# Unread products of ones on TensorE ahead of the first latent product, and the first conditioning unit moved behind the latent unit

### What is the reference?

```python
def rmsnorm(x, g):
    xf = x.astype(jnp.float32)
    y = xf * lax.rsqrt(jnp.mean(xf * xf, axis=-1, keepdims=True) + EPS)
    return (y * g.astype(jnp.float32)).astype(x.dtype)

def hybrid_layer(x, norm_g, w_in, ...):
    h = rmsnorm(x, norm_g)
    proj = h @ w_in            # latent columns c_q, c_kv, k_pe first, then dq, dk, dv, ...
    ...

def second_block(x, c, ctx, c_ctx, w_ada, b_ada, ...):
    mod_x = (jax.nn.silu(c) @ w_ada[l] + b_ada[l])[:, None, :]      # the conditioning rows
    mod_c = (jax.nn.silu(c_ctx) @ w_ada[l] + b_ada[l])[None, None, :]
    ...
```

### What was edited?

Ten products of ones with ones, 128x128, go ahead of the sums, four behind them, and fifteen more behind the wait for the root. All write the tile `flip`, whose next use overwrites it. The first layer's first conditioning unit moves from ahead of the latent unit to behind its fourth quarter.

```diff
+            def warm(n):
+
+                for _ in range(n):
+                    pe.matmul(flip[:, 0:P], ones, ones, start=True, stop=True)
+
             pe.wait_ge(ones_ready, 1)
+            warm(10)
             sums(0, range(2))
             for l in range(LAYERS):
                 sums(l, range(2, 4))
                 if l == 0:
-                    pe.wait_ge(silu_ready, 1)
-                for k in range(ADA_HEAD[l]):
-                    ada_unit(l, k)
+                    warm(4)
+                    pe.wait_ge(rsx_ready, 1)
+                    warm(15)
+                else:
+                    for k in range(ADA_HEAD[l]):
+                        ada_unit(l, k)
                 for u in range(PREP):
                     if u in QUARTER:
                         for q in range(4):
                             quarter(l, u, q)
                             if (u, q) in TURN:
                                 turn(l, TURN[u, q])
+                        if l == 0 and u == 0:
+                            pe.wait_ge(silu_ready, 1)
+                            for k in range(ADA_HEAD[0]):
+                                ada_unit(0, k)
```

### What does the profiler show before the change?

One profiled execution on the slowest core, in us unless ns is written; L12 is line 12 of the kernel. 1 busy time (PEld: TensorE's weight loads), 2 busy tenths in 40 slices (PEclk: granted clock), 3 DMA queues, 4 the chain that ended last, 5 costly groups with the idle time before them and its releaser, 6 DMA issues.

```text
span 1902.5 us, 26833 instructions
## 1 busy us (share of the span) xinstructions
PE 1840.4 (97%) x10996; PEld 1199.4 (63%) x10996; DVE 706.9 (37%) x1310; ACT 580.4 (31%) x1047; POOL 561.6 (30%) x252
## 2 busy tenths in 40 slices
PE   7999999999999999999999999999999999999997
PEld 6879999987899999666763444343443444344344
DVE  4775463437664625674441212111211212112112
ACT  4555555445555554433320110010110111110011
POOL 5776786867777877010000000000000000000000
PEclk9999999999999999999999999999999999999999
DMA  8555533485443335515779999999999999999995
GB/s 315 182 197 177 174 137 134 167 295 199 155 175 136 133 134 198 211 49 194 304 301 391 427 429 429 429 428 429 428 429 405 429 428 429 428 428 428 428 427 232
DMA packets 112140, 563.43 MB, mean 296 GB/s; under 512 B 4880, under 2 KB 24464, under 8 KB 87216
## 3 DMA queue, kind: packets, MB, share of 16 engines
q1 hardware_dynamic: 112048, 562.11, 73.8%
HBM read 561.04 MB, written 1.05 MB: 295 GB/s over the span
## 4 chain that ended last, share of the span: by engine, by line
PE 70%; DMA 24%; DVE 4%; issue 1%; ACT 1%; SPq 1%; POOL 0%; DVEq 0%; ACTq 0%
DMA ring<-in_e_in_dram 23%; PE bank L2027 16%; PE score L1130 14%; PE bank L2017 11%; PE mixed L1176 6%; PE bank L1986 3%; PE bank L905 2%; PE bank L915 2%; PE bank L946 2%; PE score L1153 1%; PE bank L1199 1%; PE mixed L2111 1%; PE flip L2092 1%; PE flip L2052 1%; PE score L2078 1%; PE score L973 1%
## 5 line engine op out<-in xcount | busy, mean ns | idle before, releaser
L2442 POOL TENSOR_TENSOR w_lo<-ring,w_hi 128x1024 fp32r<-128x1024 f32 (+1 forms) x216 | 519.2, 2417 | 205.5 <-ACT w_hi L2307 205.2
L1130 PE MATMUL score<-ring,space 128*64 128x512 f32 x1984 | 445.5, 596 | 31.9 <-DMA ring<-in_e_in_dram 30.8
L1130 PEld LDWEIGHTS score<-ring,space 128*64 128x64 f32 x1984 | 140.6, 137 | 324.7 <-issue 254.6
L2307 ACT ACTIVATE w_hi<-ring 128x1024 fp32r<-128x1024 f32 (+1 forms) x216 | 226.3, 1049 | 193.6 <-PE bank L2027 82.1
L2027 PE MATMUL bank<-h_hi,w_hi 128*128 128x256 f32 x896 | 258.4, 288 | 0.1
L2027 PE MATMUL bank<-h_lo,w_hi 128*128 128x256 f32 x896 | 252.2, 281 | 0.0
L2027 PE MATMUL bank<-h_hi,w_lo 128*128 128x256 f32 x896 | 251.0, 280 | 0.0
L1176 PE MATMUL mixed<-ring,space 128*64 128x512 f32 x1024 | 229.1, 600 | 0.0
L1437 ACT ACTIVATE space<-space 128x512 f32<-128x512 f32 x32 | 20.2, 631 | 683.1 <-DVE space L1779 683.1
L1779 DVE TENSOR_SCALAR space<-score 128x512 f32<-128x512 f32 x32 | 22.2, 693 | 403.4 <-PE score L1130 403.4
L2027 PEld LDWEIGHTS bank<-h_hi,w_hi 128*128 128x128 f32 x896 | 168.4, 188 | 2.5 <-issue 2.0
(11 more groups left out here) (385 smaller groups left out, 2346.6 us busy)
## 6 DMA issues: line engine op xcount, KB each, us to landing
ring<-in_e_in_dram SPq DMA_DIRECT2D x123, 2048.0 KB, 23.8
ring<-in_e_out_dram SPq DMA_DIRECT2D x64, 2048.0 KB, 21.9
ring<-in_w_in_dram SPq DMA_DIRECT2D x42, 2048.0 KB, 7.8
ring<-in_w_ada_dram SPq DMA_DIRECT2D x12, 1024.0 KB, 5.2
ring<-in_w_o_dram SPq DMA_DIRECT2D x6, 2048.0 KB, 7.8
ring<-in_w_qkv_dram SPq DMA_DIRECT2D x4, 2048.0 KB, 8.9
ring<-in_w_ada_dram SPq DMA_DIRECT2D x4, 2048.0 KB, 8.8
ring<-in_w_out_a_dram SPq DMA_DIRECT2D x2, 2048.0 KB, 8.4
```

The source lines that it names most:

```text
L1130: ins = pe.matmul(score[HALF * blk:HALF * blk + HALF, which * W:(which + 1) * W], xs[:, 2 * j + r, HALF * hh:HALF * hh + HALF], wk[:, blk ...
L2307: act.activation(split_part(w_hi, k), raw_part(l, k), ACT.Copy).then_inc(hi_done, 1)
L2442: pool.tensor_tensor(split_part(w_lo, k), raw_part(l, k), split_part(w_hi, k), ALU.subtract).then_inc(lo_done, 1)
```

### What were the times without the change?

| what | before |
|---|---|
| timed runs | 1898.16, 1905.2, 1904.44 us |
| median | 1904.44 us |
| profiled execution: its span, the time it has of its own | 1902.5 us |
| TensorE matmul busy | 1840.4 us (97%) |
| VectorE, ScalarE, GpSimd busy | 706.9, 580.4, 561.6 us |
| chain that ended last | PE 70%, DMA 24%, DVE 4% |

### What did the forecast say?

The vector engine was taken to set the pace until 22.27 us, TensorE from 22.40 on. The terms -0.6 + 1.0 + 2.0 were summed to about +2 us; the forecast was no change, 1905.5 us, range 1899 to 1910.

### Faster or slower?

About level: a run takes 0.21% more time than it did.

The changed kernel takes 1907.34 us (median of 22 runs, 1902.46 to 1911.1), the kernel before 1904.13 us (median of 22, 1897.41 to 1906.96). The ratio is 1.0021 with a 95% interval of 1.0015 to 1.0028: 2.9 to 5.3 us slower, under a third of a per cent. The profiled execution after took 1910.52 us, with a span of 1908.7, and lies above its median; so its differences from before are on the high side.

What follows compares the result with a forecast made beforehand.

Steps and rivals of the forecast that it cites:

- The held queue: Behind the moved conditioning unit: second conditioning load at about 30.3 us, next weight tile landing at 40 to 41; about 2 us lost.
- The unit itself: The first conditioning unit, moved from an idle stretch to behind the latent unit, takes 1.00 us of TensorE there.
- The clock in the latent unit: Second quarter, 12 products from 22.40 us: if the clock stays up, 2.3 instead of 2.8 us, 0.6 us gained.
- The sums: The ten products ahead of the sums probably don't raise their clock; if they did, 2 us would come back.
- the strongest way to a slower kernel: Seven later conditioning units each pass on a late tile: 7 x 2 us more, 1920 us; chance of slower 0.05.

### Why was the prediction right, and where it was not?

No change was forecast, at 1905.5 us in a range of 1899 to 1910; measured were 1907.34, a ratio of 1.0021. The main cause of the small loss is the one that was named, and its size was set too low: the moved conditioning unit releases a load that stands ahead of the third weight tile in one queue, in order, and the tile lands too late. In the profiled execution that cost 3.65 us of a delay of 5.16.

The forecast stood below its own sum: -0.6 + 1.0 + 2.0 is 2.4 us, which on the 1904.44 us of before gives about 1907, not 1905.5. The medians lie 3.2 us apart. All of this is small against 2% of 1900 us, so that the verdict of no change didn't hang on the terms being right, and two of the three were not. Below, the mark is the start of the same 48 products of TensorE in every kernel, at 141.14 us before and at 146.30 after; it is read from one profiled execution of each.

- **The held queue: right.** The conditioning load was forecast to go out at about 30.3 us and the tile to land at 40 to 41. They did so at 31.33 and 41.88. ScalarE stood waiting for the tile and emptied `flip`, into which TensorE's next three products (the second turn) write, only behind it; TensorE, which before had no gap there, stood for 1.94 us ahead of them. It is shown, not only argued: with the tile put ahead of the conditioning load in the queue and nothing else altered, that wait is gone, and the mark stands at 141.32. Of these 4.98 us, 1.29 are luck, since the clock fell earlier in that execution and left the latent unit quicker; about 3.7 are the wait and what followed it. With the unit moved and none of the unread products in the kernel, the wait is there in both executions profiled (2.25 and 3.38 us), and the kernel takes 1909.52 us, 5.2 above before. With the products and the unit left in its place, there is no wait, and the kernel takes 1903.9. The Trainium skill, "DMA: Bandwidth & Descriptors", section "Anatomy of one DMA — SWDGE (gpsimd) path", says, for loads that GpSimd issues, that a wait on a semaphore takes place at the issuing sequencer, and the transfer engines only work off what they were given; the trace agrees for these loads, which SyncE issues: the DMA share is 0.00 from 28 to 32 us.
- **A term left out: the clock that falls behind that wait.** The forecast put 2 us on the late tile and stopped there. In the profiled execution after, the clock is at 0.50 in 46 to 48 us, right behind the wait; the turn, the conditioning unit and the 48 products behind it take 0.52, 1.35 and 12.58 us instead of 0.33, 1.00 and 11.41, together 1.71 us more. (The turn's 0.19 of it is not the clock: with the unit moved alone it took the same 0.52 at a clock of 1.00.) So the tile costs 1.94 + 1.71 = 3.65 us, not 2.0. With the unit moved alone the clock stayed up in one execution (11.40 us for the 48 products) and fell in the other (12.77): the cost varies from run to run. In the five kernels without this wait the clock stayed at 1.00 there.
- **The unit itself: right.** 1.0 us of TensorE that had been hidden in an idle stretch was forecast; it took 1.05.
- **The clock in the latent unit: wrong.** The step that failed was that the second quarter, 12 products, would run at the full clock, for a gain of 0.6 us (2.3 instead of 2.8). The second quarter did start earlier, at 21.61 instead of 22.40, but with the first quarter over at 19.2, TensorE stood still for 2.36 us, and the clock fell to 0.51 in 22 to 24 us. The latent unit ended 0.43 us later (30.20 against 29.77), a loss and not a gain. That the wait is the reason was tested by 11 more unread products put into it: in the one execution profiled the clock stays at 1.00, and the mark comes 1.39 us earlier than with the first products alone, 0.66 earlier than before. So the gain was to be had at the mark, though the whole time doesn't show it (1903.6 us). Where the clock falls is partly chance, too: with the same 29 products and the tile put ahead in the queue, it was down at 0.50 in 18 to 20 us already and back at 1.00 when the later quarters ran.
- **The sums: wrong, but to little effect.** The ten products ahead of the sums were thought not to raise the clock for them. The sums took 3.71 us instead of 5.66, and each of the 16 records that the trace has of them 379 ns at the median instead of 614. (The granted clock of the profile reads 1.00 there in both kernels; that the clock is the reason is inferred from these lengths, not seen.) So the low part of the second input piece was not fixed at 22.27 us whatever TensorE did earlier: it was ready at 21.47. Of the 1.76 us that VectorE could begin earlier, 0.80 reached it, since four of its scalings took 3.43 us instead of 2.46 beside GpSimd's first operation. That one had moved by 0.80 only (12.57 against 13.37), because ScalarE's rounding ahead of it now waited 0.86 us for the first weight tile to land.

The four terms add up: 0.43 + 1.05 + 1.94 + 1.71 = 5.13 us against 5.16 at the mark. That execution lies above the median; over all runs the change costs 2.9 to 5.3 us. In that execution nothing gave it back: the distance at the first wait for an expert tile, at 1161.65 us, is still 5.16. Nor did it grow: the strongest way to a slower kernel, that each of the seven later conditioning units passes on a late tile of its own, 2 us each, did not come about.

What stays open: with the unit moved alone and the queue reordered, the kernel is still 1.0020 of before (1.0010 to 1.0031), of which the trace shows the unit's 1.0 us. And the whole-time intervals with and without the reordering overlap (1.0021 [1.0015, 1.0028] against 1.0011 [1.0001, 1.0022]); the case for the queue rests on the waits and on the mark less the luck in it.

### What carries over to other kernels?

Before a piece of work is moved on one engine, ask whom its end releases: here the semaphore of a 1 us unit let a load go, and all that stood behind that load in the same queue moved with it. A load that waits for a late event belongs behind the loads that don't; one entry in the order of loads took away the wait. Here unread products kept the clock only when they also filled the next wait: filling one made the work behind it end earlier, and the engine then stood longer in the wait that followed (2.36 us instead of 0.37).

### What was not expected of the hardware?

The same instructions ahead of the second quarter took different times from execution to execution: the products of ones for the sums (16 records in the trace) took 5.66, 5.20, 6.14 and 6.71 us in four executions of kernels that had nothing ahead of them. The Trainium skill, "TensorE: Matmul & The Clock Gate", section "What's actually happening", says that the activity behind the clock is observed free-running, so that the number of slow products differs between runs of one kernel; the one of these kernels that was profiled twice agrees, with 5.20 and 6.14 us.

VectorE's subtraction of 128x512 took 0.68 us alone and 2.43 us beside GpSimd. Two timelines of the kernel after, of VectorE and of GpSimd:

```profile
15.90 0.68 DVE L2517 TENSOR_TENSOR h_lo<-space,h_hi 128x512 fp32r<-128x512 f32 x1
...
19.03 2.43 DVE L2517 TENSOR_TENSOR h_lo<-space,h_hi 128x512 fp32r<-128x512 f32 x1
```

```profile
16.72 4.19 POOL L2455 TENSOR_TENSOR w_lo<-ring,w_hi 128x832 fp32r<-128x832 f32 x2 [2.21 <-ACT w_hi L2320]
```

The second subtraction ends at 21.46, 0.55 us after GpSimd (20.91). The Trainium skill, "SBUF — State Buffer", section "SBUF: two separate sides", says that VectorE with two inputs in SBUF and a GpSimd operation that reads SBUF lock each other out of a shared pair of ports for a whole instruction; the trace agrees. In the kernel after it is this, and not TensorE, that sets when the second quarter can start.

Far behind the change the clock makes whole times scatter: the run of products of line 1176 near 995 us (32 records) took 9.33 us in the profile of before (9.53 after, 9.79, 9.80 and 8.27 in three others), but 7.02 with the products alone and in two profiled executions with the unit moved. The clock in 990 to 1000 us was 0.66 before and 1.00 with the products alone. Such scatter of 2 to 3 us is as large as the effect that was measured, which is why a mark early in the trace was needed: with the unit moved alone, the first profiled execution is 3.26 us behind at the mark and still ends 1.0 us sooner than the profiled one of before (1903.33 against 1904.33 us).
